# A float32 decoder layer with 32 experts: norm by tile, two more held weight parts, last sums before the branch

**Profiler page.** One profiled execution on the slowest core, in us unless ns is written; L12 is line 12 of the kernel. 1 busy time (PEld: TensorE's weight loads), 2 busy tenths in 40 slices (PEclk: granted clock), 3 DMA queues, 4 the chain that ended last, 5 costly groups with the idle time before them and its releaser, 6 DMA issues.

```text
span 1329.5 us, 16993 instructions
## 1 busy us (share of the span) xinstructions
PE 1245.7 (94%) x7202; PEld 685.9 (52%) x7202; DVE 375.4 (28%) x589; ACT 291.0 (22%) x428; POOL 7.4 (1%) x24
## 2 busy tenths in 40 slices
PE   6999999999999999999999999999989999999896
PEld 5999999999853333333333333333333333333332
DVE  4445666676541111111111111111111111111111
ACT  4445555655431101101011010101101010101101
POOL 0000000100000000000000000000000000000000
PEclk9999999999999999999999999999999999999998
DMA  9654444476648999999999999999999999999994
GB/s 327 202 185 142 159 159 149 145 262 221 280 183 340 430 428 427 426 428 428 428 428 429 428 428 429 428 428 429 428 428 429 428 428 429 428 428 429 428 428 170
DMA packets 86395, 467.41 MB, mean 352 GB/s; under 512 B 5612, under 2 KB 59060, under 8 KB 61780
## 3 DMA queue, kind: packets, MB, share of 16 engines
q1 hardware_dynamic: 85892, 465.66, 85.8%
q0 software_dynamic: 320, 0.66, 0.2%
q10 hardware_dynamic: 144, 0.52, 0.1%
HBM read 465.78 MB, written 1.05 MB: 351 GB/s over the span
## 4 chain that ended last, share of the span: by engine, by line
PE 56%; DMA 37%; DVE 4%; issue 2%; ACT 1%; SPq 0%; DVEq 0%
PE ps L739 25%; PE ps L497 22%; DMA ring<-in_w_exp_up 16%; DMA ring<-in_w_exp_gate 15%; DMA slot<-in_w_exp_up 3%; DMA slot<-in_w_exp_gate 3%; PE ps L708 2%; PE ps L642 1%; PE ps L783 1%; DVE gates L1376 1%; DVE xg L1363 1%; PE ps L576 1%; ACT gates L1032 1%; PE ps L517 1%; PE ps L536 1%
## 5 line engine op out<-in xcount | busy, mean ns | idle before, releaser
L739 PE MATMUL ps<-ring,xg 128*64 128x512 f32 x1536 | 347.8, 597 | 23.1 <-DMA ring<-in_w_exp_gate 18.1
L739 PEld LDWEIGHTS ps<-ring,xg 128*64 128x64 f32 x1536 | 103.3, 136 | 236.4 <-issue 182.5
L497 PE MATMUL ps<-xT_hi,cut 128*128 128x256 f32 x1024 | 186.2, 282 | 4.1 <-DVE xT_lo L1097 4.1
L739 PE MATMUL ps<-ring,gates 128*64 128x512 f32 x768 | 171.5, 595 | 11.0 <-ACT gates L1032 11.0
L497 PEld LDWEIGHTS ps<-xT_hi,cut 128*128 128x128 f32 x1024 | 158.7, 190 | 5.6 <-ACT cut L869 4.5
L1105 DVE TENSOR_TENSOR cut<-ring,cut 128x1024 fp32r<-128x1024 f32 x108 | 127.3, 1222 | 100.4 <-ACT cut L869 100.3
L1281 DVE TENSOR_SCALAR bias_of<-const 128x128 fp32r<-128x128 f32 x33 | 9.4, 286 | 475.3 <-PE ps L739 475.3
L497 PE MATMUL ps<-xT_lo,cut 128*128 128x256 f32 x512 | 128.1, 282 | 0.0
L869 ACT CAST cut<-ring 128x1024 fp32r<-128x1024 f32 x108 | 107.8, 1048 | 58.0 <-PE ps L497 57.1
L739 PEld LDWEIGHTS ps<-ring,gates 128*64 128x64 f32 x768 | 53.2, 137 | 112.4 <-issue 95.7
L497 PEld LDWEIGHTS ps<-xT_lo,cut 128*128 128x128 f32 x512 | 97.4, 190 | 0.0
(11 more groups left out here) (222 smaller groups left out, 1138.8 us busy)
## 6 DMA issues: line engine op xcount, KB each, us to landing
ring<-in_w_exp_gate SPq DMA_DIRECT2D x48, 2048.0 KB, 33.0
ring<-in_w_exp_up SPq DMA_DIRECT2D x48, 2048.0 KB, 35.4
ring<-in_w_exp_down SPq DMA_DIRECT2D x48, 2048.0 KB, 34.5
ring<-in_w_in SPq DMA_DIRECT2D x30, 1024.0 KB, 5.1
qk<-in_w_exp_gate SPq DMA_DIRECT2D x8, 2048.0 KB, 31.7
slot<-in_w_exp_gate SPq DMA_DIRECT2D x8, 2048.0 KB, 34.3
qk<-in_w_exp_up SPq DMA_DIRECT2D x8, 2048.0 KB, 35.3
slot<-in_w_exp_up SPq DMA_DIRECT2D x8, 2048.0 KB, 35.4
```

The lines of the kernel that those rows point to most:

```text
L497: last = nc.tensor.matmul(bank(b, j * T, T), s_, m_, start=(c == 0 and wp + xp == 0), stop=(c == DC - 1 and wp == 1))
L739: last = nc.tensor.matmul(bank(b)[half * SLOTS:(half + 1) * SLOTS, :], w0(part, j), rows(s)[:, j, half * 512:(half + 1) * 512], start=(row ...
```

**Timings so far.**

| | before |
|---|---|
| time, median of 3 runs | 1331.6 us (1330.82 to 1333.06) |
| profiled execution: time / span | 1331.27 us / 1329.5 us |
| TensorE matmul busy | 1245.7 us (94%) |
| VectorE busy | 375.4 us (28%) |
| ScalarE busy | 291.0 us (22%) |
| DMA moved | 467.41 MB, mean 352 GB/s |
| chain of waits by engine | PE 56%, DMA 37%, DVE 4%, issue 2%, ACT 1% |

**Computes.**

```python
u = rms_norm(h, norm_mix)                       # x * rsqrt(mean(x*x) + EPS) * gain
h = h + hybrid_mixer(u, w_in, ...)              # u @ w_in (1024 x 7680), attention, conv, gates, w_out
h = h + memory_cross_attention(rms_norm(h, norm_cross), rms_norm(mem, norm_mem), w_cq, w_ckv, w_co)
u = rms_norm(h, norm_moe)
top_w, top_idx = softmax over the top 4 of (u @ router_w + router_b)
for e in range(32):                             # for the tokens that chose e
    gate = minimum(u @ w_eg[e] + b_eg[e], 7);  lin = clip(u @ w_eu[e] + b_eu[e], -7, 7)
    h += top_w * ((gate * sigmoid(1.702 * gate) * (lin + 1)) @ w_ed[e] + b_ed[e])
return rms_norm(h, norm_final)
```

**Modification.**

- x comes as two DMAs, one a tile, the first pieces of weights are issued ahead of the small vectors, and the mixer norm's gain is loaded as a whole row to all partitions. Each tile is squared, scaled and multiplied by the gain on its own; the turned tile is split into its halves straight from PSUM. The vectors are turned ahead of the third group of projections.
- The first expert's first gate half (part 0) is loaded to the place of the gates, and part 7 in four rows to three dead places (the old normed rows, a piece of v, the distances). Parts 10 to 15 wait for parts 1 to 6, and from part 16 on the distance is eight again. The down bias is loaded by GpSimd after the first half of expert 0 has been used.
- VectorE, not ScalarE, copies y; the last rows are added before the branch; the last norm is written and stored in halves of a tile.

```diff
-        x_whole = gates[:, :, :, :].rearrange("p a c t -> p (a c t)")[:, 0:DC * T].rearrange("p (c t) -> p c t", c=DC)
+        g_mix = gates[:, :, :, :].rearrange("p a c t -> p (a c t)")[:, 0:D]
...
+        g_fin = region(D)
+        spread = nc.alloc_sbuf_tensor_at("spread", [P, TT, 2 * SLOTS], F32, offset=conv_at)
...
         outp = normed
-        g_fin = flat_v[:, 2 * MH * T:2 * MH * T + D]
+        square_out = (kmT[:, :, :].rearrange("p m t -> p (m t)"), vm[:, :, :].rearrange("p a n -> p (a n)"))
+        FIRST, NINTH = 8, 9
+        ninth_rows = (flat_qk[:, 0:D], flat_qk[:, D:2 * D], flat_v[:, 2 * MH * T:2 * MH * T + D], const[:, C_DIST:C_DIST + D])
...
+        def part_place(w, k, fours=0, peeled=False):
             n = 6 * w + k
-            return SLOT_ORDER[n % len(SLOT_ORDER)], 3 * fours + n // len(SLOT_ORDER) + 1
+            if peeled and n in (0, 7):
+                return (FIRST, 1) if n == 0 else (NINTH, 3)
+            if peeled and n < 7:
+                return SLOT_ORDER[n - 1], 1
+            return SLOT_ORDER[(n + 6) % 8], 3 * fours + (n - 10) // 8 + 2
+        def used_up(n):
+            e, k = n // 6, n % 6
...
-            return (slot(s) if s < 6 else more_slots[s - 6]).rearrange("p (c n) -> p c n", c=4)
+            whole = slot(s) if s < 6 else flat_g if s == FIRST else more_slots[s - 6]
+            return whole.rearrange("p (c n) -> p c n", c=4)
+        def row(s, j):
+            return ninth_rows[j] if s == NINTH else rows(s)[:, j, :]
...
+        def load_part(sp, n, peeled, free):
+            w, k = n // 6, n % 6
+            place_, _ = part_place(w, k, 0, peeled)
+            sp.wait_ge(*free)
+            if place_ == NINTH:
+                for at, count in ((0, 2), (2, 1), (3, 1)):
+                    dst = flat_qk[:, 0:2 * D].rearrange("p (c n) -> p c n", c=2) if count == 2 else \
+                        ninth_rows[at].rearrange("p (c n) -> p c n", c=1)
+                    sp.dma_start(dst, part_source(w, k)[:, at:at + count, :]).then_inc(s_slot[place_], 16)
+            else:
+                sp.dma_start(rows(place_), part_source(w, k)).then_inc(s_slot[place_], 16)
...
-            sp.dma_start(h[:, :, :], io["x"].rearrange("(a p) d -> p a d", p=P)).then_inc(s_x, 16)
+            for tt in range(TT):
+                sp.dma_start(h[:, tt, :], io["x"][tt * P:(tt + 1) * P, :]).then_inc(s_x[tt], 16)
             sp.dma_start(ident, io["const"][:, 0:P]).then_inc(s_ident, 16)
+            for n in range(6):
+                sp.dma_start(land[n], w_in_q[n]).then_inc(s_land[n], 16)
             for row, name, n in ((V_MEM, "norm_mem", DC), (V_MIX, "norm_mix", DC), (V_CROSS, "norm_cross", DC),
                                  (V_BGATE, "b_gate", 2 * DC), (V_CONV, "conv_w", CONV_K * DC),
                                  (V_MOE, "norm_moe", DC)):
                 sp.dma_start(vec_rows[row:row + n, :], io[name].rearrange("(a n) -> a n", n=P)).then_inc(s_vec, 16)
-            for n in range(6):
-                sp.dma_start(land[n], w_in_q[n]).then_inc(s_land[n], 16)
...
-            first = ((s_unit, 2 + U_CKV), (s_unit, 2 + U_CQ), (s_lo, 2 * U_CQ), (s_lo, 2 * UNITS_D),
-                     (s_unit, 2 + UNITS_D), (s_unit, 2 + UNITS_D), (s_hp, 2 * TT), (s_lg, 1))
-            load_expert(sp, 0, 0, first[0:6])
-            load_expert(sp, 1, 1, first[6:8] + eight_before(1)[2:])
-            for w in range(2, 4):
-                load_expert(sp, w, w, eight_before(w))
+            for n, free in ((1, (s_unit, 2 + U_CKV)), (2, (s_unit, 2 + U_CQ)), (3, (s_lo, 2 * U_CQ)),
+                            (4, (s_lo, 2 * UNITS_D)), (5, (s_unit, 2 + UNITS_D)), (6, (s_unit, 2 + UNITS_D)),
+                            (7, (s_unit, 2 + UNITS_D)), (0, (s_cv, TT)), (8, (s_hp, 2 * TT)), (9, (s_lg, 1))):
+                load_part(sp, n, True, free)
+            for n in range(10, 16):
+                load_part(sp, n, True, used_up(n - 9))
+            for n in range(16, 24):
+                load_part(sp, n, True, used_up(n - 8))
...
             for tt in range(TT):
-                sp.wait_ge(s_out, tt + 1)
-                sp.dma_start(io["out"][tt * P:(tt + 1) * P, :], outp[:, tt, :]).then_inc(s_store, 16)
-            sp.wait_ge(s_store, 16 * TT)
+                for half in range(2):
+                    cs = slice(half * 512, (half + 1) * 512)
+                    sp.wait_ge(s_out, 2 * tt + half + 1)
+                    sp.dma_start(io["out"][tt * P:(tt + 1) * P, cs], outp[:, tt, cs]).then_inc(s_store, 16)
...
             pool.wait_ge(s_hp, 2 * TT)
+            nc.gpsimd.memset(spread[:, :, :], 0.0).then_inc(s_zero, 1)
+            pool.wait_ge(s_half, 1)
             nc.gpsimd.memset(y_sb, 0.0).then_inc(s_zero, 1)
-            nc.gpsimd.memset(spread[:, :, :], 0.0).then_inc(s_zero, 1)
             pool.wait_ge(s_zero, 6)
             for half in range(2):
                 pool.dma_start(y_sb[half * SLOTS:half * SLOTS + E, :],
                                io["b_exp_down"][:, half * 512:(half + 1) * 512]).then_inc(s_bd, 16)
+            pool.dma_start(g_fin, io["norm_final"].rearrange("(a d) -> a d", a=1).to_broadcast([P, D])).then_inc(s_gfin, 16)
...
-                pe.wait_ge(s_ident, 16)
                 pe.wait_ge(s_vec, 16 * 6)
-                nc.tensor.transpose(bank(2, 0, V_ALL), vec_rows, ident[0:V_ALL, 0:V_ALL]).then_inc(s_vecT, 1)
+                nc.tensor.transpose(bank(7, 0, V_ALL), vec_rows, ident[0:V_ALL, 0:V_ALL]).then_inc(s_vecT, 1)
...
-            turn_vectors()
+            pe.wait_ge(s_ident, 16)
             turn_normed(0)
...
-            with pe.Fori(0, GROUPS) as g:
+            def group(g):
                 for n in range(6):
                     pe.wait_ge(s_evac, 6 * g + n + 1)
                     project_cut(n % 2, n % 2, n < 4, 12 * g + 2 * n).then_inc(s_unit, 1)
+            with pe.Fori(0, GROUPS - 1) as g:
+                group(g)
+            turn_vectors()
+            group(GROUPS - 1)
...
                 gather(w % 2)
-                wide(5, 2, w, fours, lambda part, j: xg[:, w // 2, 4 * part + j, us], 1).then_inc(s_up, 1)
+                wide(5, 2, w, fours, lambda part, j: xg[:, w // 2, 4 * part + j, us], 1, None, peeled).then_inc(s_up, 1)
+                if first:
+                    pe.wait_ge(s_bd, 32)
                 pe.wait_ge(s_sprT, count)
                 pe.wait_ge(s_ysb, count)
...
-            pe.wait_ge(s_bd, 32)
             for w in range(4):
-                expert_body(w, 0, w + 1, w + 2, w // 2 + 2, w + 1, first=(w == 0))
+                expert_body(w, 0, w + 1, w + 2, w // 2 + 2, w + 1, first=(w == 0), peeled=True)
             with pe.Fori(1, E // 4) as i:
                 for w in range(4):
                     expert_body(w, i, 4 * i + w + 1, 4 * i + w + 2, 2 * i + w // 2 + 2, 4 * i + w + 1)
             last_rows(E)
+            add_rows(final=True)
             pe.wait_ge(s_rounds, 1)
...
                                         PICKS * r + 2 * i + w // 2 + 2, BIAS_SELECTORS * r + 4 * i + w + 1)
                     last_rows(E * r + E)
-            add_rows(final=True)
...
+            act.dma_start(g_mix, io["norm_mix"].rearrange("(a d) -> a d", a=1).to_broadcast([P, D])).then_inc(s_gmix, 16)
             act.wait_ge(s_warm, 1)
             load_sqrt_table()
...
-            act.wait_ge(s_x, 16)
-            sumsq_std(0, lambda tt: h[:, tt, :])
-            for tt in range(TT):
-                act.wait_ge(s_xT, tt + 1)
-                nc.scalar.copy(xT_hi[:, :, tt * P:(tt + 1) * P], x_whole[:, :, tt * P:(tt + 1) * P]).then_inc(s_xhi, 1)
+            for tt in range(TT):
+                act.wait_ge(s_x[tt], 16)
+                nc.scalar.activation(normed[:, tt, :], h[:, tt, :], ACT.Square,
+                                     accum_out=sumsq[:, tt:tt + 1]).then_inc(s_sq, 1)
+                act.wait_ge(s_xvar, tt + 1)
+                nc.scalar.activation(std[:, tt:tt + 1], var[:, tt:tt + 1], ACT.Sqrt).then_inc(s_xstd, 1)
+            for tt in range(TT):
+                act.wait_ge(s_trn, tt + 1)
+                nc.scalar.copy(xT_hi[:, :, tt * P:(tt + 1) * P], bank(4 + 2 * tt, 0, D).rearrange("p (c t) -> p c t", c=DC))\
+                    .then_inc(s_xhi, 1)
...
-                nc.scalar.activation(normed[:, tt, cs], h[:, tt, cs], ACT.Square,
+                nc.scalar.activation(square_out[tt][:, cs], h[:, tt, cs], ACT.Square,
...
-            act.dma_start(g_fin, io["norm_final"].rearrange("(a d) -> a d", a=1).to_broadcast([P, D])).then_inc(s_gfin, 16)
...
                 act.wait_ge(s_sprt, FREE + count)
                 nc.scalar.copy(spreadT, bank(4, 0, TT * P).rearrange("p (a t) -> p a t", a=TT)).then_inc(s_sprT, 1)
-                act.wait_ge(s_y, count)
-                nc.scalar.copy(y_sb, bank(7)).then_inc(s_ysb, 1)
...
+            dve.nop().then_inc(s_ysb, FREE)
             dve.nop().then_inc(s_conv, FREE)
-            dve.wait_ge(s_vecT, 1)
```

(122 more changed lines are left out.)

4 lines of the change are left out of this document (2 added, 2 removed).

**After the run.** Change in run time: -0.65%.

| | before | after |
|---|---|---|
| time, median of 5 runs | 1331.27 us (1330.82 to 1333.06) | 1322.65 us (1317.99 to 1323.23) |
| ratio, 95% interval | | 0.9935 [0.992, 0.995] |
| profiled execution: span | 1329.5 us | 1320.9 us |
| projections start | 17.18 us | 15.53 us |
| gate product of expert 0 ends | 406.23 us | 405.44 us |

The two profiled executions differ by 8.6 us, like the medians, and the difference splits in three: TensorE reaches the end of the first gate product 0.8 us earlier, the 32 experts behind it take 3.6 us less, and the tail 4.2 us less.

A forecast was written before the change was run, and what follows sets the result against it. It took TensorE's wait for normed rows, then TensorE to about 380 us, then expert-weight DMA from about 460 us as bounds; 3 + 1.7 + 3.5 = 8.2 us gave 1323.5 us, range 1319 to 1327.5.

The forecast's parts named there:

- the front: Start of the kernel up to the projections: by-tile norm with the gain applied in it starts the projections 3 us earlier.
- the held parts: Expert weights loaded before expert 0: two more parts, 9.8 us of transfer, fit an idle queue gap; 1.7 us stays.
- the tail: After the last expert matmul: last norm begins at 1319.5 instead of 1322.6 us, 3.1 us; halved stores 0.4 us.
- the squares would begin when half of x is in: Front: by tile, squares begin once half of x is in; part of the 3 us.
- the vectors hold the norm back: Front of the kernel before: the vectors land at 7.2 us and hold the norm back; part of the 3 us.
- this moves all behind it: After the front: projections starting 3 us earlier move everything behind them.
- part 18: Expert weight load waiting for a place freed at 450.2 us: starts only 1.7 us earlier; bandwidth bounds both versions from there.
- takes its own branch for 4.5 us: Tail: VectorE copies y, then takes its own branch, about 4.5 us, so the last norm begins at 1319.5 us.
- The halved stores: End of the kernel: storing in halves gives 0.4 us.
- The rival: Expert 0: late down bias makes TensorE stand some 12 us and free places later, about 1335 us; chance of slower 0.02.

**Why the prediction was right, and which of its steps were not.**

The forecast of 1323.5 us (1319 to 1327.5) held the measured 1322.65 us, and the direction was right. Its three terms, for the front, the held parts of expert weights and the tail, were 3 + 1.7 + 3.5 = 8.2 us; measured, they are 0.8 + 3.6 + 4.2 = 8.6 us in the profiled executions. The total came out by luck: the front was put too high by 2.2 us, the held parts too low by about 1.3 to 1.9 us, and the tail too low by 0.7 us.

**Main cause.** Two parts of the change make nearly all of the gain of 8.6 us. First, the last sums run ahead of the branch over rounds: with them put back behind it, everything else kept, the kernel took 1326.2 us, 3.6 us more, and the gap between the last expert matmul and the last sums was 5.3 us again instead of 0.9 us, the sums themselves 2.1 us instead of 1.1 us. Second, ten parts of the experts' weights, 2 MB each, are loaded ahead of the first expert instead of eight: with eight, the kernel took 1325.9 us, 3.2 us more, and in two profiled executions in which TensorE starts expert 0 at the same moment (393.7 us) the last product began at 1301.5 us with eight held and at 1298.5 us with ten. The new front is worth 0.8 us in the profiled pair; with the old front put back the median was 1323.8 us, 1.2 us more, which the scatter of the runs leaves open.

**The front, said to be worth 3 us.** The step that failed is that the squares would begin when half of x is in, earlier than before. The first half of x landed at 5.6 us, when the whole of x had landed before: of the 1.20 MB that had moved by 6 us, 0.52 MB were the new row of gains for all partitions, and of the 1.33 MB before none. The squares began at 5.61 us after and at 5.64 us before. Nor did the vectors hold the norm back by more than 0.15 us, as the forecast had it: before, both squares ended at 7.82 us and the vectors were copied at 7.97 us. What the front really saved is the second tile's square ahead of the first norm, less the longer product with the gain (1.28 us where a scaling took 0.76 us), together 0.6 us up to the first transpose, and 1.0 us behind it, where on the chain a high copy and one subtraction stand for a product with the gain and two subtractions, and the transposes take 0.25 us longer. That is 1.65 us at the start of the projections.

The second step that failed is that this moves all behind it. It moved the expert stage by 0.8 us. In both executions the first projections run at half pace: matmuls of 256 columns start 0.21 us apart until about 21.7 us and 0.12 us apart after. The timeline of TensorE's matmuls in the kernel before:

```profile
21.40 0.41 PE L497 MATMUL ps<-xT_lo,cut 128*128 128x256 f32 x1
21.61 0.83 PE L497 MATMUL ps<-xT_hi,cut 128*128 128x256 f32 x5
22.27 0.28 PE L497 MATMUL ps<-xT_lo,cut 128*128 128x256 f32 x1
```

and in the kernel after:

```profile
21.24 0.41 PE L542 MATMUL ps<-xT_hi,cut 128*128 128x256 f32 x1
21.45 0.41 PE L542 MATMUL ps<-xT_lo,cut 128*128 128x256 f32 x1
21.66 0.31 PE L542 MATMUL ps<-xT_hi,cut 128*128 128x256 f32 x1
21.81 0.28 PE L542 MATMUL ps<-xT_lo,cut 128*128 128x256 f32 x1
21.93 0.29 PE L542 MATMUL ps<-xT_hi,cut 128*128 128x256 f32 x1
```

The pitch of 0.21 us is nearly twice that of 0.12 us behind it, as the 1.2 GHz level is half of 2.4 GHz. The 1.65 us won were spent at that level, so they bought about 0.8 us of work; by 120 us the two kernels stand 0.8 us apart (120.84 against 120.04 us), and so they do at 384 us. All six profiled executions bear this out: the norm ahead of the router starts 364.7 us after the midpoint between the first matmul of the projections and the first closely spaced one, within 0.1 us, though the first matmul moves from 15.3 to 17.5 us and the close pitch from 19.1 to 21.8 us.

**The held parts, said to be worth 1.7 us.** The mechanism was right: of 9.8 us of transfer most is given back, as expert 0 frees its first reusable place later and all later parts wait for eight places as before. Only the size was off: it was 3.0 us between the two executions that up to there differ in nothing else, and 3.6 us between before and after, beside the shift of TensorE. The forecast took part 18 (the first half of expert 3's gate) as the load from which on the queue never stands, and its 1.7 us put that load's data at 453.9 us in the kernel before; the summed rates put it at about 454.6 us, for that queue lost time at each restart too. And the forecast did not count that the place came free 0.8 us earlier: the load was issued at 449.5 instead of 450.3 us. With these it comes to 1.7 + 0.7 + 0.8 = 3.2 us. By 480 us the weights' queue had moved 1.54 MB more, 3.6 us of transfer at 428 GB/s, and both kernels move the same 346.9 MB from there to 1290 us. The last expert matmul ends 4.4 us earlier; the 0.8 us that are left are no more than executions differ by, for with the last sums put back behind the branch, which changes nothing before them, expert 0's gate product ended at the same 405.4 us and the last expert matmul 1.0 us later. TensorE itself first waits for weights at 732 us before and 786 us after: until then it uses up the lead, but the end is set by when the queue stopped standing.

**The tail, said to be worth 3.1 + 0.4 us.** The step that failed is that VectorE, after copying y, takes its own branch for 4.5 us and holds the last norm until 1319.5 us. It had 2.5 us of idle time between the copy (ends 1310.45 us) and the square it waits for (1312.9 us), and started without delay; ScalarE had loaded its table at 1303.3 us, while TensorE ran the last product. So the norm starts 5.3 us earlier against the last expert matmul, not 3.1 us: 4.3 us are the gap, and 1.0 us, which the forecast did not have, are the last sums themselves. Before, they ran behind more than 5 us without a matmul at a granted clock of 0.50 and took 2.10 us; after, they run at 1.00 and take 1.14 us. The halved stores were sized about right, 0.3 us of the 0.4. But 1.1 us is given back behind the norm: from VectorE's first step to the end it is 8.0 us after and 6.9 us before; with the sums put back behind the branch it was 6.5 us. What the copy of y by VectorE is worth by itself was not tried.

**The rival**, said to end at about 1335 us, was that the down bias, fetched only during expert 0, would come late. Nothing in the chain of after waits for it: its two loads landed in 2.1 us, as the weights' queue stood empty then.

**What to carry to other kernels.**

When a stream of weights is the limit, more places filled ahead don't shift the end by their transfer time, but by what is left once the queue again stands at a place in use; walk the parts through the first two or three experts, or read the lead off the rates of two traces. Work that needs no branch belongs ahead of it: an empty branch cost TensorE over 4 us here and the matmuls behind it ran at half clock, and engines that wait anyway take theirs for nothing. Time won ahead of a stretch that starts at half clock is halved: 1.65 us became 0.8 us. Splitting the first load brought its first half no earlier here, where 0.5 MB of another load started beside it.

**What the runs showed of the hardware.**

**Two stretches of half clock, neither the same in every execution, move the whole kernel by over 4 us.** Busy time by stretch of the kernel after (last numbers: granted clock, DMA share, GB/s):

```profile
392.00:396.00 4.00, 3.60 (x21) 3.34 (x21) 1.58 (x5) 0.00 (x0) 0.00 (x0) 0.72 0.31 131
396.00:400.00 4.00, 4.00 (x11) 1.25 (x12) 2.51 (x13) 0.00 (x0) 0.00 (x0) 0.50 0.01 2
400.00:404.00 4.00, 4.00 (x20) 1.19 (x18) 0.00 (x0) 0.00 (x0) 1.62 (x4) 0.92 0.00 0
```

and of the kernel with whole-tile stores, which is the same up to there:

```profile
392.00:396.00 4.00, 4.00 (x26) 2.33 (x27) 2.73 (x12) 0.00 (x0) 0.00 (x0) 1.00 0.00 0
396.00:400.00 4.00, 4.00 (x22) 1.30 (x19) 0.42 (x3) 0.00 (x0) 2.15 (x4) 1.00 0.06 18
400.00:404.00 4.00, 4.00 (x29) 2.51 (x27) 1.89 (x5) 2.29 (x3) 0.00 (x0) 1.00 0.90 266
```

Before, after, and the kernel with the sums behind the branch fell to a granted clock of 0.50 (1.2 GHz) there, behind a router stage in which TensorE has short matmuls and gaps; the other three stayed at 2.4 GHz. From the norm ahead of the router to the end of expert 0's gate product it takes 22.1 us in the three that fell and 18.8 us in the three that did not, so the fall costs 3.3 us. The three that stayed had also reached the close pitch earlier in the projections, at 19.1, 19.1 and 21.0 us against 21.7 to 21.8 us. Both together: expert 0's gate product ends at 405.4 us after and at 400.7 us with whole-tile stores, 1.4 us of it from the projections, and as the freed places set the stream, the last expert matmul ends 4.1 us earlier (1309.7 and 1305.6 us). Since before and after had both stretches alike, their difference is not touched by this.

The times show it too. For the changed kernel and those with eight held, whole tiles and the old front, the seven runs of the lower bunch (1318.0 to 1322.9 us) all have a mean granted clock of 0.997, and the sixteen of the upper one (1322.0 to 1326.5 us) have 0.993 to 0.996; within one kernel the means of the two are 3.9 to 4.8 us apart. The kernel before and the one with the sums behind the branch also have runs in between. The Trainium skill, "TensorE: Matmul & The Clock Gate", section "What's actually happening", says that the array runs at 1.2 GHz by default and that activity releases the throttle to 2.4 GHz; the trace agrees in both levels. Why equal code gets the fall in one execution and not in the next was not tried.

**The granted clock of the profile missed the first slow stretch.** It stands at 1.00 from 15 to 22 us, where the matmuls of 256 columns are 0.21 us apart, against 0.12 us from 22 us on at the same 1.00.

**A last store with a tail.** In the four executions with the last sums ahead of the branch (after, eight held, whole tiles, old front), packets at 10 to 40 GB/s trail the last store, and from VectorE's last product to the end it takes 3.5 to 4.5 us; in the two with the branch ahead it takes 3.1 us (before, whole tiles) and 2.5 us (halves). The kernels after and with the sums behind the branch differ in that order alone, so the trail goes with it; what these packets wait for is open.
